# A list of slots for routed experts, made as a table on TensorE and kept on chip; router logits over column quarters

### Which function is being tuned?

```python
logits = (h @ w_router).astype(jnp.float32) + b_router
top_val, top_idx = lax.top_k(logits, TOP_K)
...
dest = pad_start[sorted_e] + (ar - start[sorted_e])   # slot of each (token, choice), experts padded to 128 slots
buf_tok = jnp.full((n_pad,), T, jnp.int32).at[dest].set(flat_tok[order])   # token of each slot
...
def expert_block(args):                  # 128 slots of one expert
    tok, g, e = args
    xb = h_pad[tok]
    ...
```

### What was edited?

The logits are computed with the router's weights (32 columns, in the second layer 20 and zeros) as the stationary operand and 512 tokens as the moving one; the eight pieces of the inner dimension go to four groups of 32 columns of TensorE, whose four partial sums ScalarE copies out of PSUM and TensorE adds up with a matrix `join` of four identities. In `places` VectorE splits each slot number into a block and a place in the block, compares both with running numbers, multiplies the block's comparison by the token number, and TensorE multiplies the two comparisons into a table of 128 places by n_blocks + 1 blocks, kept on chip as `slot_token`. The blocks take a column of this table by a copy on GpSimd. Some steps of `places` no longer wait for the one before, and the counts are summed ahead of the positions.

```diff
@@ setup
+            for i in range(P // 32):
+                at = slice(i * 32, (i + 1) * 32)
+                pool.wait_ge(s.selected, 4 + i)
+                pool.tensor_copy(k.join[at], k.ident[at, i * 32:(i + 1) * 32]).then_inc(s.selected, 1)
+            pool.wait_ge(s.selected, 4 + P // 32)
@@ places
             for t in range(TX):
+                mm = pe.matmul(ps_count[0:experts, 0:1], mask[:, t, :], k.ones[:, 0:1], start=t == 0, stop=t == TX - 1)
+            mm.then_inc(s.counted, 1)
+            for t in range(TX):
                 for u in range(t + 1):
...
+            for j in range(top):
+                pe.wait_ge(s.found, j + 1)
+                for t in range(TX):
+                    mm = pe.matmul(ps_table[:, 0:n_blocks + 1], b.is_at[:, j, t, :], b.is_block[:, j, t, :],
+                                   start=j == 0 and t == 0, stop=j == top - 1 and t == TX - 1)
+            mm.then_inc(s.tabled, 1)
...
+            step(dve.tensor_scalar(b.block[:], b.dest[:], 1.0 / P, -127.0 / 256.0, ALU.mult, ALU.add))
+            step(dve.tensor_copy(b.blockf[:], b.block[:]))
+            step(dve.scalar_tensor_tensor(out=b.at[:], in0=b.blockf[:], scalar=-float(P), in1=b.dest[:], op0=ALU.mult,
+                                          op1=ALU.add))
+            dve.wait_ge(s.ids_made, 1)
+            for j in range(top):
+                step.later(dve.tensor_tensor(b.is_at[:, j], spread(k.numbers[:], 1, TX),
+                                             b.at[:, j, :].unsqueeze(2).to_broadcast([P, TX, P]), ALU.is_equal))
+                step(dve.tensor_tensor(b.is_block[:, j], spread(k.numbers[:, 0:n_blocks + 1], 1, TX),
+                                       b.blockf[:, j, :].unsqueeze(2).to_broadcast([P, TX, n_blocks + 1]), ALU.is_equal))
+                step.reach(dve.tensor_tensor(b.is_block[:, j], b.is_block[:, j],
+                                             b.ids[:].unsqueeze(2).to_broadcast([P, TX, n_blocks + 1]), ALU.mult),
+                           s.found, j + 1)
+            step.later(dve.tensor_copy(r.dest[:], b.dest[:].rearrange("p j t -> p t j")))
...
+            dve.wait_ge(s.tabled, 1)
+            step(dve.tensor_copy(r.slot_token[:], ps_table[:, 0:n_blocks + 1]))
-        @block.gpsimd
-        def _(pool):
...
-            pool.dma_start(r.slot_token.rearrange("(p b) o -> p (b o)", p=P), b.zeros[:]).then_inc(s.scattered, 16)
...
-            for t in range(TX):
-                for j in range(top):
-                    i = t * top + j
-                    pool.indirect_dma_start(r.slot_token, bass.IndirectOffsetOnAxis(ap=r.dest[:, i:i + 1], axis=0),
-                                            b.ids[:, t:t + 1], None).then_inc(s.scattered, 16)
-            pool.wait_ge(s.scattered, 16 * (1 + TX * top))
@@ logits_of
-            for t in range(TX):
-                for kc in range(DC):
-                    mm = pe.matmul(psum[:, 0, t * width:(t + 1) * width], turned[:, kc, t * P:(t + 1) * P],
-                                   b.w[:, kc, :], start=kc == 0, stop=kc == DC - 1)
+            for kc in range(DC):
+                g = kc % groups
+                mm = pe.matmul(psum[g * 32:(g + 1) * 32, 0, :], b.w[:, kc, :], turned[:, kc, :], start=kc < groups,
+                               stop=kc >= DC - groups)
             mm.then_inc(s.summed, 1)
+            pe.wait_ge(s.kept, 1)
+            for t in range(TX):
+                mm = pe.matmul(psum[:, 1, t * 32:(t + 1) * 32], c.partial[:, t * P:(t + 1) * P], k.join[:], start=True,
+                               stop=True)
+            mm.then_inc(s.joined, 1)
+        @block.scalar
+        def _(act):
+            act.wait_ge(s.summed, 1)
+            act.copy(c.partial[:], psum[:, 0, :]).then_inc(s.kept, 1)
@@ gather_tokens (now called by both layers)
-    pool.dma_start(b.slot_ids[:], r.slot_token[ds(block_no * P, P), :] if not isinstance(block_no, int) else
-                   r.slot_token[block_no * P:(block_no + 1) * P, :]).then_inc(s.gathered, 16)
-    pool.wait_ge(s.gathered, value + 16)
+    pool.tensor_copy(ids, r.slot_token[:, ds(block_no, 1)] if not isinstance(block_no, int) else
+                     r.slot_token[:, block_no:block_no + 1]).then_inc(s.ids_made, 1)
+    pool.wait_ge(s.ids_made, block_no + 1)
     pool.sem_inc(s.taken, 1)
-    pool.indirect_dma_start(b.rows[:], None, rows, bass.IndirectOffsetOnAxis(ap=b.slot_ids[:, 0:1], axis=0))\
-        .then_inc(s.gathered, 16)
+    pool.indirect_dma_start(out, None, rows, bass.IndirectOffsetOnAxis(ap=ids, axis=0)).then_inc(gathered, 16)
```

More of the change, by code:

```diff
@@ L221, in _ @@
             pool.memset(k.one[:], 1.0).then_inc(s.filled, 1)
-            pool.iota(k.numbers[:], [[1, 64]], base=0, channel_multiplier=0,
+            pool.iota(k.numbers[:], [[1, P]], base=0, channel_multiplier=0,
                       allow_small_or_imprecise_dtypes=True).then_inc(s.filled, 1)
@@ L234, in _ @@
                                pattern=[[1, P]], channel_multiplier=-1).then_inc(s.selected, 1)
-            pool.wait_ge(s.selected, 4)
+            for i in range(P // 32):
[3 more added lines that the diff above has]
+            pool.wait_ge(s.selected, 4 + P // 32)
 def clear_slots(k):
@@ L1353, in places, with _ @@
     nc, psum = core.nc, core.psum
+    n = top * TX
     with buffers(core, pos=[P, TX, experts], full=[experts, 4], wide=[experts, P], count=[experts, 1],
[L1355 to L1359, removed]
+                 ends=[experts, 1], passed=[experts, n_blocks], prod=[P, 2, TX, experts], dest=[P, top, TX],
+                 block=[P, top, TX, I32], blockf=[P, top, TX], at=[P, top, TX], ids=[P, TX],
+                 is_at=[P, top, TX, P], is_block=[P, top, TX, n_blocks + 1]) as b, \
+            stage(core, name, "counted", "rounded", "summed", "compared", "listed", "ids_made", "found", "tabled",
+                  "vector_step") as (block, s):
+        ps_pos, ps_count, ps_start, ps_end, ps_total, ps_blocks, ps_table = (psum[:, i, :] for i in range(7))
+        @block.gpsimd
+        def _(pool):
+            pool.iota(b.ids[:], [[P, TX]], base=0, channel_multiplier=1, allow_small_or_imprecise_dtypes=True)\
+                .then_inc(s.ids_made, 1)
+            pool.wait_ge(s.ids_made, 1)
         @block.tensor
@@ L1363, in _ @@
             for t in range(TX):
+                mm = pe.matmul(ps_count[0:experts, 0:1], mask[:, t, :], k.ones[:, 0:1], start=t == 0, stop=t == TX - 1)
+            mm.then_inc(s.counted, 1)
+            for t in range(TX):
                 for u in range(t + 1):
-                    pe.matmul(ps_pos[:, t * experts:(t + 1) * experts], k.before[:] if u == t else k.ones[:],
-                              mask[:, u, :], start=u == 0, stop=u == t)
-            for t in range(TX):
-                mm = pe.matmul(ps_count[0:experts, 0:1], mask[:, t, :], k.ones[:, 0:1], start=t == 0, stop=t == TX - 1)
+                    mm = pe.matmul(ps_pos[:, t * experts:(t + 1) * experts], k.before[:] if u == t else k.ones[:],
+                                   mask[:, u, :], start=u == 0, stop=u == t)
             mm.then_inc(s.counted, 1)
@@ L1381, in _ @@
             step = Steps(dve, s.vector_step)
-            step(dve.memset(b.zeros[:], 0))
-            dve.engine_nop().then_inc(s.cleared, 1)
             dve.wait_ge(s.counted, 1)
-            step(dve.tensor_copy(b.pos[:], ps_pos[:, 0:TX * experts].rearrange("p (t e) -> p t e", t=TX)))
             for i in range(4):
-                step(dve.tensor_scalar(b.full[:, i:i + 1], ps_count[0:experts, 0:1], float(P * i), None, ALU.is_gt))
+                (step if i == 3 else step.later)(dve.tensor_scalar(b.full[:, i:i + 1], ps_count[0:experts, 0:1],
+                                                                   float(P * i), None, ALU.is_gt))
             dve.tensor_reduce(b.count[:], b.full[:], AX, ALU.add).then_inc(s.rounded, 1)
@@ L1391, in _ @@
             dve.tensor_scalar(b.wide[:], k.ones[0:experts, :], b.count[:, 0:1], None, ALU.mult).then_inc(s.rounded, 1)
+            dve.wait_ge(s.counted, 2)
+            step(dve.tensor_copy(b.pos[:], ps_pos[:, 0:TX * experts].rearrange("p (t e) -> p t e", t=TX)))
             dve.wait_ge(s.summed, 1)
@@ L1396, in _ @@
             if in_pairs:
-                step(dve.tensor_scalar(r.blocks[0:1, n_blocks:n_blocks + 1], ps_total[0:1, 0:1], 0.5, -0.75, ALU.mult,
-                                       ALU.add))
-            else:
-                step(dve.tensor_scalar(r.blocks[0:1, n_blocks:n_blocks + 1], ps_total[0:1, 0:1], -1.0, None, ALU.add))
+                step.later(dve.tensor_scalar(r.blocks[0:1, n_blocks:n_blocks + 1], ps_total[0:1, 0:1], 0.5, -0.75,
+                                             ALU.mult, ALU.add))
+            else:
+                step.later(dve.tensor_scalar(r.blocks[0:1, n_blocks:n_blocks + 1], ps_total[0:1, 0:1], -1.0, None,
+                                             ALU.add))
@@ L1402, in _ @@
             for t in range(TX):
```

(111 more changed lines are left out.)

### Where does the old version spend its time?

How to read it: one execution, slowest core, us unless ns; L and a number is a source line. 1 busy time by engine, 2 the same in 40 slices (tenths; PEclk the granted TensorE clock), 3 DMA queues, 4 the chain that set the end, 5 groups by cost and what they waited for, 6 DMA issues and landing times. The chain is left out here.

```text
span 3423.5 us, 33651 instructions
## 1 busy us (share of the span) xinstructions
PE 2800.0 (82%) x11084; PEld 1755.8 (51%) x11084; DVE 1697.0 (50%) x2192; ACT 1270.9 (37%) x2148; POOL 388.3 (11%) x285
## 2 busy tenths in 40 slices
PE   7869746966999999999999995899499458574992
PEld 1247424553666666666666663567366228343441
DVE  3431536434666666666666666210466664431114
ACT  2321244413445554445544452110366504211331
POOL 0000100003211121111121122000000021001111
PEclk9979877977999999999999997898799678785996
DMA  7831630107999999999999995310000000303995
GB/s 278 299 105 41 217 102 1 56 27 279 368 353 353 340 348 346 354 352 352 337 348 351 353 355 183 135 51 25 5 1 1 1 1 1 111 13 119 339 365 177
DMA packets 368498, 671.12 MB, mean 196 GB/s; under 512 B 32570, under 2 KB 100442, under 8 KB 368379
## 3 DMA queue, kind: packets, MB, share of 16 engines
q1 hardware_dynamic: 354980, 630.16, 51.2%
q0 software_dynamic: 13440, 39.93, 3.2%
HBM read 611.71 MB, written 58.34 MB: 196 GB/s over the span
## 5 line engine op out<-in xcount | busy, mean ns | idle before, releaser
L1677 PE MATMUL psum<-weight_slots,turned 128*128 128x512 f32 x792 | 357.9, 595 | 3.7 <-ACT x_high L1733 3.7
L1774 DVE TENSOR_TENSOR w_low<-more,w_high 128x2048 fp32r<-128x2048 f32 x99 | 265.2, 2679 | 119.8 <-ACT w_high L1746 119.8
L1774 DVE TENSOR_TENSOR w_low<-weight_slots,w_high 128x2048 fp32r<-128x2048 f32 x99 | 254.5, 2599 | 35.5 <-ACT w_high L1746 35.5
L1683 PE MATMUL psum<-w_high,x_high 128*128 128x512 f32 x528 | 259.8, 492 | 0.0
L565 PE MATMUL psum<-weight_slots,whole 128*128 128x512 f32 (+3 forms) x704 | 242.2, 505 | 19.2 <-PEq L156 15.1
L1752 ACT ACTIVATE sig<-glu 128x256 f32<-128x256 f32 x132 | 55.1, 418 | 525.2 <-DVE glu L1785 525.2
L1677 PE MATMUL psum<-more,act_turned 128*128 128x512 f32 x528 | 237.5, 592 | 0.0
L1746 ACT CAST w_high<-weight_slots 128x2048 fp32r<-128x2048 f32 x99 | 187.8, 1898 | 113.6 <-PE psum L1687 113.5
L1677 PEld LDWEIGHTS psum<-weight_slots,turned 128*128 128x128 f32 x792 | 148.1, 190 | 152.5 <-issue 147.5
L1684 PE MATMUL psum<-w_high,x_low 128*128 128x512 f32 x528 | 207.1, 392 | 0.0
L565 PEld LDWEIGHTS psum<-weight_slots,whole 128*128 128x128 f32 x704 | 132.5, 198 | 120.5 <-issue 108.8
(11 more groups left out here) (438 smaller groups left out, 5222.4 us busy)
## 6 DMA issues: line engine op xcount, KB each, us to landing
weight_slots<-in_w_mlp SPq DMA_DIRECT2D x99, 2048.0 KB, 12.7
more<-in_w_mlp SPq DMA_DIRECT2D x99, 2048.0 KB, 10.7
slot_rows<-y SPq DMA_DIRECT2D x51, 512.0 KB, 5.3
weight_slots<-in_w_ada SPq DMA_DIRECT2D x12, 2048.0 KB, 9.5
weight_slots<-in_w_mod SPq DMA_DIRECT2D x12, 2048.0 KB, 8.7
slot_rows<-zeros SPq DMA_DIRECT2D x1, 24576.0 KB, 74.6
weight_slots<-in_w_in SPq DMA_DIRECT2D x9, 2048.0 KB, 8.4
weight_slots<-in_w_gate SPq DMA_DIRECT2D x36, 512.0 KB, 6.6
```

Of the source, the lines that this page charges most:

```text
L1677: pe.matmul(psum[:, bank, :], x[:, kc, :], slots[c][:, kc, :], start=kc == 0, stop=False)
L1683: pe.matmul(psum[:, bank, :], high[:, kc, :], w, start=False, stop=False)
L1774: dve.tensor_tensor(b.w_low[:, c % 2], slots[c][:, SK:, :], b.w_high[:, c % 2].bitcast(F32), ALU.subtract).then_inc(s.low_made, 1)
```

### How fast was the old version?

| what | us |
|---|---|
| time, median of 3 runs (lowest to highest) | 3430.41 (3428.31 to 3433.35) |
| the profiled execution: its own time, its span | 3425.24, 3423.5 |
| first layer: matmuls of the logits, from 735.91; granted clock 0.63 in the stretch 735 to 748 | 11.53 |
| second layer: the same; granted clock 0.52 in the stretch 3089.6 to 3103.4 | 13.49 |
| first layer: 16 indirect writes of the list, first start to last start | 766.75 to 785.95 |
| first layer: first load of weights issued | 792.46 |
| second layer: slots known (cast of dest) | 3123.00 |
| second layer: 8 indirect writes of the list, first start to last start | 3124.04 to 3133.04 |
| second layer: first load of weights issued | 3140.33 |
| granted clock in the stretches 766 to 806 and 3124 to 3155 | 0.50, 0.50 |
| waits of TensorE in 830 to 2060 (blocks of the first layer) | none listed |

### What happened to the run time?

Faster: a run takes 1.5% less time than it did.

The changed kernel takes 3374.86 us (3373.33 to 3382.57, 4 runs) against 3429.36 us before, 54.5 us less. The ratio, estimated from all runs and so not quite the quotient of the medians, is 0.9845 (95% interval 0.9827 to 0.9864). Its profiled execution took 3374.24 us, span 3372.4 us, 51.1 us less than the span of before.

The account below looks back on a forecast made before the run. The prediction took the unoverlapped chain of logits, choice, places and first gather ahead of each layer's blocks as the bound; 19.5 + 14 + 8 - 1, about 40 us saved, gave 3390 us, range 3381 to 3400.

Parts of the forecast that it names:

- That time taken off ahead of the blocks comes off the end: Before each layer's first block matmul nothing overlaps, so savings there shorten the kernel; gathers inside the loop give nothing.
- the four copies in setup: Setup: the four copies add 1 us.
- The list, 19.5 and 14 us: From choice to first expert matmul: on-chip table replaces writes and list load, saving 19.5 us in layer one, 14 in two.
- the comparisons: Building the first layer's table: four rounds, each a 128x512 comparison and two smaller ones, about 5.8 us.
- the steps ahead of the slots: Before the slots are known: the reordered counts give 2 us in each layer.
- the weights would not be the last wait: First layer's first block matmul: weights come only about 17 us earlier, but are not the last wait now.
- The logits, 4 us a layer: Router logits: sixteen 512-column passes replace 64, taking 5 to 7 us plus 2.5, so about 4 us saved per layer.
- serial groups: Router logits: if the column groups ran serially, they would cost some 4 us more per layer.
- The copy and the join: After the logits' passes: copying and joining the partial sums takes 2.5 us.
- The clock: Router logits: the new quarter-column passes run at about half clock, taking 5 to 7 us.
- The way to the other side: Blocks' loop: earlier gathers hinder weight loads, 1.3 us for each of 33 blocks, returning 43 us, so 3433 us.
- the forecast's 40 us: Whole kernel: 19.5 + 14 for the list, 8 for the logits, less 1 for setup, about 40 us saved.

Follow-up runs that it names:

- the logits alone: The kernel before with only the new logits (four column groups, join, four copies in setup), list still scattered to DRAM: 3416.06 us against 3428.45, ratio 0.9963.
- the table alone: The changed kernel with the old logits put back (64 passes, no join): 3401.20 us, ratio 0.9911 to the kernel before.

### Why the forecast had the direction and missed the size

The main cause of the 54.5 us is that two serial chains ahead of the experts' blocks became shorter, with nothing beside them to hide it: in the profiled executions the list's way, from the choice of experts to the first matmul with their weights, fell from 57.9 to 39.7 and from 48.1 to 33.3 us in the two layers (33.0 us), and the logits' way, from the last turned features to the choice, from 14.8 to 6.2 and from 21.3 to 12.9 (17.0 us). With each part put in by itself the same stretches shortened by 33.4 and by 16.3 us.

- **That time taken off ahead of the blocks comes off the end** was right: 23.0 us were gained at the first matmul of the first layer's blocks and 22.5 when they ended, and the second layer added its own share. (The two ways of the first layer became 26.8 us shorter; the changed kernel reached them 3.8 us later. The old kernel with half its writes, whose code is that of before up to the writes, reached them 3.4 us later too, so this is how executions differ.) For the same reason the 1 us that the forecast took off for the four copies in setup can't be seen.
- **The list, 19.5 and 14 us**, was nearly right: 18.2 and 14.8. Of these, 15.5 and 11.6 us lie between the slots being known and the first gather (forecast 17.3 and 12.9: the comparisons cost what was forecast, but in the first layer the last matmuls took 2.9 us for 2, and copies and change of stage 2.7 for 1.3), 2.2 and 2.5 in the steps ahead of the slots, where the counts were put first and waits dropped (forecast 2 each; no run changes these alone), and the rest behind the gather's issue. The reason was right too: with half of the indirect writes left out of the old kernel the stretches fell by 15.2 us, 1.27 us a write, while sending the finished table through DRAM cost 11.2 us over the two layers. What failed is that in the first layer the weights would not be the last wait: the turned rows were ready at 780.7 us, and the first matmul waited until 783.2 for weights, which gave away some 2.5 us.
- **The logits, 4 us a layer**, is the term of the sum that failed: 8.6 and 8.4 us, of which 7.8 and 8.0 lie between the first pass and the addition of the bias. The forecast said that column quarters "at about half clock should take 5 to 7 us", extending the 0.33 us a pass that halves show in the attention stages. The sixteen passes took 1.92 us in the first layer, 0.12 us each, and 2.92 in the second. Forced into one column group they took 7.0 and 8.8, so the four groups do run side by side, as the forecast had assumed; that is worth 10.1 of the 17.0 us, and its 4 us a layer for serial groups was near (5.2 and 4.9). The copy and the join, 1.8 and 2.6 us, were sized well at 2.5.
- **The clock** is where most of that term went wrong: the forecast took about half clock for the new passes, as the old ones had it (0.63 and 0.52 over their stretches). By its own proportion (half of 0.33 us, sixteen times; the halves ran at a granted clock of 1.00) the passes would take 2.6 us at full clock, an estimate that lies between the two measured times. Before, the 64 passes ran at a granted clock of 0.79 and then 0.50, the 1.2 GHz level, the clock falling while TensorE was busy with them, as the windows show:

```profile
735.00:741.00 6.00, 5.09 (x35) 5.12 (x36) 0.00 (x0) 0.00 (x0) 0.00 (x0) 0.79 0.01 3
741.00:748.00 7.00, 6.43 (x31) 6.29 (x30) 0.29 (x1) 0.00 (x0) 0.00 (x0) 0.50 0.00 0
```

After, the passes of the first layer run at 1.00, the 2.4 GHz level; in the second the clock falls within them:

```profile
738.90:741.00 2.10, 1.92 (x16) 0.50 (x16) 0.00 (x0) 0.08 (x1) 0.00 (x0) 1.00 0.00 0
...
3063.00:3067.00 4.00, 2.92 (x16) 0.50 (x16) 0.00 (x0) 0.10 (x1) 0.00 (x0) 0.71 0.01 1
```

  That the passes are soon over does not explain it by itself: with all of them in one column group the first layer's ran for 7.0 us, at 1.00 throughout (0.81 in the second layer). Why it fell further under the old passes was not tried.

- **The way to the other side**, earlier gathers that hinder the weight loads of a loop with 94% DMA, did not come: 33 blocks took 1293.8 us before and 1294.3 after. The second layer's 18 blocks ran 2.4 us shorter (209.1 to 206.8 us from the first matmul with their weights to the start of the last). In the other kernels with the table they took 207.5 to 208.1, in the two others that write the list by indirect DMAs 209.4 and 210.9, so a part of this may belong to the table; no run isolates it.

With the logits at 8.6 and 8.4 in place of 4 and 4 the forecast's 40 us become 49, and the four ways measure 50.0. The remaining 4 us to the medians' 54.5 are not traced to the change: the profiled execution of before, at 3425.24 us, lies 4 us below its median, and the rest of the span, outside the four ways, differs between the profiled executions by up to 11.5 us.

The Trainium skill, "TensorE: Matmul & The Clock Gate", Part 3, says that matmuls whose outputs lie in different strips of 32 PSUM partitions run concurrently, and gives 2.38 times for three such tiles with 512 columns. The traces agree and add the fourth: 7.03 us in one group against 1.92 us in four is 3.7 times, both at a granted clock of 1.00. "TensorEngine Tiling (Array Packing)", "When to Use Tiling", also in the Trainium skill, recommends exchanging the operands with fourfold column tiling where the moving side has 32 columns. Here that, with a clock that stayed at 1.00, took the passes from 11.5 to 1.9 us in the first layer.

### What carries over to other kernels?

Where a small product (32 outputs, a deep inner dimension) stands on a serial path, make the small side stationary and give the pieces of the inner dimension to the four column groups: here 1.9 us in place of 11.5, plus 1.8 for adding the four up. Count the indirect writes of a list by their issue, one after the other on GpSimd (1.27 us each here), before thinking of DRAM's latency; a table from comparisons and matmuls replaces them where the list is short and the engines idle. Take the clock of a stage that is rewritten as open: the old passes' half clock did not carry over to the new ones. Check a gain by stretches cut at the same instructions: the logits alone and the table alone shortened their stretches by 16.3 and 33.4 us, within 0.3 us of the whole change's 50.0, while their medians fell short of its 54.5 us by some 15.

### What was not expected of the hardware?

A copy of one 128x1 column on GpSimd took 0.19 us ahead of the loop and 2.21 us inside the first layer's loop, where it follows a partition broadcast, and 0.2 us again in the second layer, whose loop has none. Tile view of the kernel after (duration in ns, least, median, most):

```profile
L1606 POOL COPY slot_ids<-slot_token x52: 182/2210/2212, 769.3 to 3268.4; 128x1 int32 x49, 128x1 int32<-128x1 int32 x3
```

It costs nothing here, since no wait of TensorE is listed in the first layer's blocks. Why it happens was not tried; the copy's record begins before that of the broadcast ends (829.16 against 826.07 + 3.26 us), so it may hold some of the broadcast's own time.
